# The first two row tiles of a transformer layer's input projection: statistics from the transposed tile, h in PSUM, and the first jobs' passes sorted

## The diff under test

For tiles 0 and 1 (`EARLY_X = 2`) the row copy is no longer loaded. ACT squares the transposed tile in two halves (step `columns`), DVE adds up the slices of each half (`tensor_reduce` over the slice index), and PE adds over the partitions with a matmul of ones (fp32, 128 columns, two of them into one bank). ACT takes the square root of the 128 x 128 result and DVE its reciprocal, 128 x 128, written back to PSUM. Meanwhile POOL multiplies the tile by the gain into `x_gain`. DVE then multiplies `x_gain` by 1/rms into PSUM banks 2 to 5, in two halves, and ACT and DVE take the high and the low part of h from there.

The constants `data` come as columns behind tile 0 in one array `x_first`, which is loaded in two transfers; POOL copies them out. Since `x_stage` is free as soon as the squares and `x_gain` are made, piece 2 and piece 3 wait for those and no longer for the low part of h.

PE's eight jobs of the first two tiles (`FIRST_JOBS`) run in three passes of eight matmuls, each with waits of its own: high parts, low rows of h, low parts of the weights (for `("v", 1, 0)` the last two swapped). The first two passes of `("v", 0, 0)` and `("v", 0, 1)` are steps of their own, `high` and `low_h`, placed ahead of other steps. DVE's low parts of v0, v1 and v3 are made in later steps (`lo`).

```diff
+        self.late_lo = [("v", 0), ("v", 1), ("v", 3)]
+        add(("columns", 0))
+        split(("v", 0))
+        job(("ss", 0))
         add(("root", 0))
-        job(("ss", 0))
+        split(("v", 1))
         add(("norm", 0))
-        split(("v", 0))
+        add(("lo", ("v", 0)))
         add(("hilo", 0))
-        split(("v", 1))
-        square(1)
-        add(("root", 1))
+        add(("high", ("v", 0, 0)))
+        add(("low_h", ("v", 0, 0)))
+        add(("columns", 1))
+        add(("lo", ("v", 1)))
+        split(("v", 2))
         job(("ss", 1))
-        add(("norm", 1))
-        split(("v", 2))
         self.jobs.append(("v", 0, 0))
         add(("job", ("v", 0, 0)))
+        add(("root", 1))
+        split(("v", 3))
+        add(("high", ("v", 0, 1)))
+        add(("low_h", ("v", 0, 1)))
+        add(("norm", 1))
         add(("hilo", 1))
-        split(("v", 3))
+        add(("lo", ("v", 3)))
...
-                if p >= 2:
+                if p >= 2 + EARLY_X:
                     wait_h(sp, p - 2)
+                elif p >= 2:
+                    sp.wait_ge(columns_squared, 2 * (p - 1))
+                    sp.wait_ge(x_gained, p - 1)
+                elif p == 0:
+                    sp.dma_start(xf[:, 0:KT * P // 2], x_first[:, 0:KT * P // 2]).then_inc(half_loaded, 16)
+                    sp.dma_start(xf[:, KT * P // 2:], x_first[:, KT * P // 2:]).then_inc(x_loaded[0], 16)
+                    return
...
-            load_rows(0)
-            sp.dma_start(data[:, :], data_c).then_inc(consts_loaded, 16)
             load_x(0)
             load_w(0)
             load_w(1)
-            load_rows(1)
+            load_x(1)
             sp.dma_start(offs[:, :], offsets).then_inc(offsets_loaded, 16)
-            load_x(1)
             load_w(2)
             load_w(3)
             load_w(4)
+            load_rows(EARLY_X)
+            load_w(5)
+            load_rows(EARLY_X + 1)
...
+            pool.tensor_tensor(x_gain[:, 0, :, :], xs[:, 0, 0, :, :],
+                               xf[:, KT * P + D_G:KT * P + D_G + KT].unsqueeze(2).to_broadcast([P, KT, P]), ALU.mult
+                               ).then_inc(x_gained, 1)
+            pool.tensor_copy(data[:, :], xf[:, KT * P:KT * P + ND]).then_inc(prepared, 1)
...
+                elif st[0] == "columns":
+                    p = st[1]
+                    wait(act, columns_summed, 2 * p)
+                    for half in range(2):
+                        act.wait_ge(half_loaded if (p, half) == (0, 0) else x_loaded[p], 16)
+                        act.activation(x_square[:, k_half(half), :], xs[:, p, 0, k_half(half), :], ACT.Square
+                                       ).then_inc(columns_squared, 1)
...
+                if st[0] == "columns":
+                    p = st[1]
+                    for half in range(2):
+                        dve.wait_ge(columns_squared, 2 * p + half + 1)
+                        dve.tensor_reduce(x_sums[:, p, half, :], x_square[:, k_half(half), :].rearrange("p k n -> p n k"),
+                                          AX.X, ALU.add).then_inc(columns_summed, 1)
+                elif st[0] == "root" and st[1] < EARLY_X:
+                    p = st[1]
+                    dve.wait_ge(rooted, p + 1)
+                    chain(dve.reciprocal(inverse_first(p), x_inv[:, p, :]))
...
+                    for half in range(2):
+                        dve.tensor_tensor(h_first(p, half), x_gain[:, p, k_half(half), :],
+                                          inverse_first(p).unsqueeze(1).to_broadcast([P, KT // 2, P]), ALU.mult
+                                          ).then_inc(normed_h, KT // 2)
...
+            def high_parts(j):
+
+                bank_free(j)
+                pe.wait_ge(h_hi_first, 2 * (j[1] + 1) if j[0] == "v" else 2 * EARLY_X)
+                pe.wait_ge(w_hi, max(plan.act_hi.index(q) for q in panels_of(j)) + 1)
+                first_pass(j, 0, 0, True, False)
```

172 lines of the change are left out of this document (137 added, 35 removed).

## The program it belongs to

```python
def rms_norm(x, g):
    y = x * lax.rsqrt(jnp.mean(x * x, axis=-1, keepdims=True) + 1e-6)
    return y * g

def hybrid_layer(x, w_in, b_in, sinks, rel_bias, w_br_a, w_br_b, w_out, g_pre, g_post):
    h = rms_norm(x, g_pre)                                   # x: (1, 2048, 1024) float32
    z = jnp.einsum('bsd,dp->bsp', h, w_in) + b_in
    qa, ka, va, ga, qf, kf, vf, gf, fz, ma, mb = split_columns(z)
    ya = swa_sink_attention(qa, ka, va, sinks, rel_bias) * silu(ga)      # window of 128, 8 heads
    yb = forgetting_attention(qf, kf, vf, log_sigmoid(fz)) * silu(gf)    # causal, 8 heads of 64
    merged = sigmoid(ma) * (ya @ w_br_a) + sigmoid(mb) * (yb @ w_br_b)
    return x + rms_norm(merged @ w_out, g_post)
```

## Where the time went without the edit

| | us |
|---|---|
| median of 3 runs | 399.74 (399.25 to 423.84) |
| the profiled execution | 397.29 |
| span of its slowest core (core 2) | 395.6 |
| spans of its 8 cores | 394.1 to 395.6 |

### One profiled run, no edit

How to read it: one execution, slowest core, us unless ns; L and a number is a source line. 1 busy time by engine, 2 the same in 40 slices (tenths; PEclk the granted TensorE clock), 3 DMA queues, 4 the chain that set the end, 5 groups by cost and what they waited for, 6 DMA issues and landing times.

```text
span 395.6 us, 8148 instructions; the slowest of 8 cores (394.1 to 395.6 us)
## 1 busy us (share of the span) xinstructions
PE 365.3 (92%) x3097; PEld 282.9 (72%) x3097; DVE 258.3 (65%) x666; ACT 210.8 (53%) x445; POOL 85.7 (22%) x98
## 2 busy tenths in 40 slices
PE   0488899999999999999999899999999999899994
PEld 0276788646886468874588678888898988786651
DVE  2645887237363635552237577998899898677775
ACT  2664954725553444623225375666777668364623
POOL 1157700400422040402020014422222212100000
PEclk9999999999999999999999999999999999999998
DMA  7998779160265231110140437877756728757002
GB/s 202 322 335 275 211 246 314 56 212 17 97 207 162 106 100 60 56 53 2 22 60 8 139 132 211 215 212 208 196 148 194 172 101 261 273 176 276 28 0 106
DMA packets 18351, 61.04 MB, mean 154 GB/s; under 512 B 2026, under 2 KB 3594, under 8 KB 18314
## 3 DMA queue, kind: packets, MB, share of 16 engines
q1 hardware_dynamic: 18314, 60.53, 49.5%
HBM read 59.24 MB, written 1.28 MB: 153 GB/s over the span
## 4 chain that ended last, share of the span: by engine, by line
PE 71%; DVE 11%; DMA 8%; ACT 3%; issue 3%; POOL 2%; SPq 1%; DVEq 0%
PE bank L1409 33%; PE bank L1402 19%; DMA w_stage<-w_p 6%; PE bank L1382 5%; PE bank L1502 4%; PE bank L1439 3%; PE bank L1487 3%; DMA w_stage_early<-w_v 2%; DVE w_ring L1183 2%; DVE scores_odd L1257 1%; DVE probs_t L1293 1%; PE bank L1464 1%; POOL wk L876 1%; ACT w_ring L995 1%; PE bank L1368 1%
## 5 line engine op out<-in xcount | busy, mean ns | idle before, releaser
L1409 PE MATMUL bank<-h_own,w_ring 128*128 128x256 f16 (+1 forms) x792 | 93.0, 274 | 1.6 <-issue 1.6
L1409 PEld LDWEIGHTS bank<-h_own,w_ring 128*128 128x128 f16 x792 | 76.3, 98 | 12.5 <-issue 1.7
L1402 PE MATMUL bank<-wv,h_chunks 128*128 128x260 f16 x672 | 76.6, 274 | 0.0
L1409 PE MATMUL bank<-h_chunks,wk 128*128 128x512 f16 (+1 forms) x384 | 74.1, 352 | 0.0
L1402 PEld LDWEIGHTS bank<-wv,h_chunks 128*128 128x128 f16 x672 | 65.7, 98 | 9.7
L1409 PEld LDWEIGHTS bank<-h_chunks,wk 128*128 128x128 f16 x384 | 37.5, 98 | 34.0
L1183 DVE SCALAR_TENSOR_TENSOR w_ring<-w_stage,w_ring 128x1024 f16<-128x1024 f32 x42 | 51.7, 1232 | 7.5 <-ACT w_ring L995 6.2
L1109 DVE SCALAR_TENSOR_TENSOR keys<-bank,bias,keys 64x512 f16<-64x512 f32 (+1 forms) x40 | 25.7, 643 | 42.3 <-ACT keys L934 41.8
L934 ACT ACTIVATE keys<-bank,bias 64x512 f16<-64x512 f32 (+1 forms) x40 | 23.9, 597 | 46.2 <-PE bank L1409 45.9
L866 POOL TENSOR_SCALAR w_ring<-w_stage 128x1024 f16<-128x1024 f32 x19 | 21.2, 1118 | 86.8 <-PE bank L1409 85.0
L1051 ACT ACTIVATE probs_t<-bank 128x512 f16<-128x512 f32 x40 | 23.6, 590 | 25.3 <-PE bank L1487 25.3
(11 more groups left out here) (163 smaller groups left out, 548.2 us busy)
## 6 DMA issues: line engine op xcount, KB each, us to landing
w_stage<-w_p SPq DMA_DIRECT2D x44, 512.0 KB, 5.4
x_stage<-x_tiles SPq DMA_DIRECT2D x17, 512.0 KB, 6.3
x_rows_early<-x_natural SPq DMA_DIRECT2D x9, 512.0 KB, 7.9
c_row<-forget_c SPq DMA_DIRECT2D x8, 576.0 KB, 5.3
x_rows<-x_natural SPq DMA_DIRECT2D x8, 512.0 KB, 9.2
w_out_stage<-w_p SPq DMA_DIRECT2D x8, 512.0 KB, 6.1
c_row<-forget_c SPq DMA_DIRECT2D x8, 448.0 KB, 5.5
w_stage_early<-w_v SPq DMA_DIRECT2D x2, 520.0 KB, 10.4
```

Source lines behind the costliest of these rows:

```text
L1402: ins = pe.matmul(dst[:, 0:2 * VP], h_of(c, a)[:, k, t * P:(t + 1) * P], wv16[:, b, k, 2 * g * VP:2 * (g + 1) * VP], **flags)
L1409: ins = pe.matmul(dst[:, 0:n_cols], w[a][:, k, :], h_of(c, b)[:, k, 0:n_cols], **flags)
```

## Expected

The front was taken as bound by transfers up to k3: 3.1 us for the bytes plus the 1.01 us norm wait, gain 4.1; 399.74 - 4.1 = 395.6 us, range 393.8 to 399.2.

## Timing with the edit

| | before | changed |
|---|---|---|
| time, median | 399.5 (398.97 to 423.84, 4 runs) | 395.48 (395.36 to 395.62, 4 runs) |
| the profiled execution | 397.29 | 395.53 |
| span of its slowest core | 395.6 (core 2) | 393.8 (core 3) |
| spans of its 8 cores | 394.1 to 395.6 | 390.0 to 393.8 |

Some executions of every kernel, here the one of 423.84, had cores whose mean granted clock was 0.82 to 0.96, and took 417 us or more, whatever the kernel: these executions are left out of every ratio and time that follows, and these cores out of every mean span.

The account below looks back on a forecast made before the run.

Parts of the forecast that it names:

- The bound: First 48 us: PE's and the loads' chains both pass through k3's arrival, so transfers bound the front.
- term for the norm's wait: ACT ahead of piece 2's high part: its 1.01 us wait for DVE's norm goes, as k2 lands earlier.
- k3 at 32.7: Load queue: 1024 KB less ahead of panel k3 at 333 GB/s lands it 3.1 us earlier, at 32.7.
- Rival A: Loads: transfers do not come earlier; k3 gains 1 us or nothing, time 397.7 or 398.7; chance 0.18.
- rival C: Loads: faster first 10 us, k3 up to 1.5 us earlier still, at 31.2; gain 5.3, time 394.4; chance 0.10.
- From k3 to the event: ACT and DVE: piece 2's high part at 34.9, then 9.2 us to piece 3's ss matmul at 44.1.
- The front's own work: New steps on tiles 0 and 1: reduce 0.6 us, reciprocal 0.95, PE's first pass near 12.9.
- Rival D: DVE's reduces 0.6 us longer, twice a tile, 2.4 us in all; gain 1.8, time 397.9; chance 0.12.
- The gap ahead of the event: PE ahead of piece 3's ss matmul: an idle time of up to a microsecond.
- The stream behind it carries the shift one for one: PE after piece 3's ss matmul runs full, so that event's shift of 4.1 us reaches the end unchanged.
- rival B: PE's passes: bursts keep TensorE at its lower clock until the v jobs are done; time 401.1; chance 0.06.
- The port rule: DVE's low part of v0 contends with POOL's second gain for SBUF: up to 1.3 us later, worst 398.5.

Follow-up runs that it names:

- e1: Changed kernel with two unused 512 KB loads put back in the queue ahead of piece 2, k2, piece 3 and k3; 397.99 to 398.83 us, ratio 0.997.
- e6: Kernel before with one edit, the load of piece 3 issued behind panel k3; 395.96 us, ratio 0.993.
- e3: Changed kernel with pieces 2 and 3 again loaded only after the low part of h of tiles 0 and 1; 394.76 and 395.68 us, ratio 0.989.
- e5: Changed kernel with 12 unused matmuls filling PE's gap ahead of the ss matmul of piece 3; 394.53 us, ratio 0.9887.

## Looking back

### Why the prediction was right, and where it was not

The time came as forecast, 395.48 against 395.6, and the mechanism holds in the main: the front waited for transfers, and two row copies less ahead of the last one are the larger part of the gain. That the two numbers agree to 0.1 us is partly luck, as the steps show:

- **The bound.** Right that it is transfers: putting 1024 KB back made the mean core 3.5 us longer (e1), and moving 1024 KB behind k3 in the kernel before gave 2.5 (e6). Not right is that both chains passed through the arrival of k3: in the kernel before the event followed k2, at 14.17 to 14.19 us on all eight cores. The prediction had that chain in its term for the norm's wait, which it tied to k2's copy, so its sum does not miss it.
- **k3 at 32.7.** Right for core 2, where it went from 35.82 to 32.51. Core 2 had been the latest of the eight before, though: on the mean of the cores k3 went from 34.94 to 32.76, 2.2 us and not 3.1. The price of the bytes was right, as e1 moved k3 by 3.0 with 1024 KB; the 0.8 between is what k3 in e1 was later than before, and its cause stays open. Rival A (34 or later) did not come, nor rival C's 31.2. k2 was put at 27.8 and came at 28.08; the norm at 30, and came at 29.85. That the earlier releases gain nothing was right (e3).
- **From k3 to the event.** Right: the wait for the norm is gone, h at 34.75 (34.9 forecast), 9.15 us to the event (9.2), the event at 43.90 (44.1). On the mean of the cores the wait was worth 1.3 us and not 1.0, and the event moved by 3.45 and not 4.1.
- **The front's own work.** Here one term was mis-sized: the reduce was put at 0.6 us, with twice that as its upper end, and took 1.02 or 1.03: the nearest row was an instruction of another kind, and no run tests what makes this one longer. The others fit: squares 0.63, reciprocal 0.96, norm and low part 1.28 or 1.29 for two, gain 1.90. PE's rows show no idle time that the loads of the offsets would explain. The first pass started at 12.80 to 13.78 against 12.9; core 2 is the 13.78, as v1 landed there at 11.68 in place of 10.7 and held ACT; and `("v", 2, 0)` ended at 42.6, inside 42.4 to 45.7. Rival D had put the reduces 0.6 us longer, which is nearly right (0.42), but not its consequence: the v jobs still ended at 28.15.
- **The gap ahead of the event.** Put at up to a microsecond, measured at 1.28 to 1.88 on six of eight cores. PE was about 1.4 us earlier than the forecast's middle (`("v", 2, 0)` ended at 42.6 and not at 44.0).
- **The stream behind it carries the shift one for one.** Right for the mean core: in the two profiled executions the event moved by 3.45 and the mean core's span by 3.3 (394.8 to 391.5); against the timed runs of before on other chips the mean core gained 4.0 to 4.5. For the core that sets the time it failed on one point that no step had: behind the larger gap one core falls to 0.50 for some 3.5 us and loses 1.7. What that is worth in time can only be estimated: in the four runs the next core is 0.4 to 1.2 us shorter than the slowest, so without the fall the time would be near 394.8. e5's 394.53 agrees, but its interval overlaps with the changed kernel's and its loads differed. The lower level of the clock that rival B feared came, then, at the event, and did not last among the passes: from 19.58 on 16 matmuls of the passes took 1.93 us, and from 21.94 on 56 took 113 ns each.
- **The port rule.** The prediction weighed it as DVE's low part of v0 against POOL's second gain, up to 1.3 us late. On two cores of eight it came just so (2.95 and 2.93 us, second pass 1.5 later), on the other six POOL was the one to wait. That it cost nothing in the changed kernel was luck of the slack: cores 6 and 7 had their gaps at 0.15 and 0, where the others had 1.28 to 1.88.
- **The sum.** It was made against core 2 of the profiled execution and gave 393.2; the profiled execution came at 395.53, as the mean core gained less than core 2 and another core, with the fall of the clock, was the slowest. The median of before stood 2.2 above its profiled execution, and that of after on it, so that the forecast of the median was nearer than that of the trace. Nothing in the prediction foresaw that; this is the luck in the agreement. The 399.74 that it started from is also the median with 423.84 among the three runs; from 399.25 the same 4.1 gives 395.2.

### What to carry to other kernels

Look for the last transfer that a front waits for: it is the one whose distance to the event is the same on every core, 14.17 to 14.19 us from k2 before and 11.39 or 11.40 from k3 after. Add up the bytes ahead of it in the queue, and try first to move a load behind it: one moved load in the kernel before was worth 2.5 us on the mean core, against 4.0 to 4.5 for the whole change, and the change, that move and one reordering of ACT together gave 1.8 percent. Once the transfer is early, the order of the first jobs counts, which it hardly did before (some 2.7 us against 0.8). And compare the slowest cores' clocks before believing that a gain on one core is a gain of the kernel.

### What the runs showed of the hardware that was not expected

- An idle time of PE of 1.26 to 1.88 us was followed by the level of 1.2 GHz (0.50) on 5 of 17 cores, all five behind 1.87 or 1.88 us, at a cost of 1.7 us where it was measured; one of up to 0.86 us at the same place on none of 56. On one core (core 6 of e1) it came right behind two gaps of 1.35 and 1.19 us. Which core it hits changes from run to run.
- Two instructions of DVE and POOL whose order is decided by 0.04 us: the first keeps its 1.24 or 1.90 us, the second takes up to 2.95. One wait on POOL makes it the same on all cores.
- The reduce of 128x512 fp32 to 128x128 across slices takes 1.02 or 1.03 us on DVE, where a product of a 128x512 with one input in PSUM takes 0.69. What makes the difference is not shown.
